# Mixture-of-experts down product of a decoder layer: a form for 32 rows on four column groups

### What is the reference?

```python
def expert_block(args):
    tok, e = args
    gu = t[tok] @ w_gate_up[e] + b_gate_up[e]           # 1024 -> 2048
    gate = jnp.minimum(gu[:, 0::2], SWIGLU_LIMIT)
    up = jnp.clip(gu[:, 1::2], -SWIGLU_LIMIT, SWIGLU_LIMIT)
    act = (up + 1.0) * gate * jax.nn.sigmoid(SWIGLU_ALPHA * gate)
    return act @ w_down[e] + b_down[e]                  # 1024 -> 1024, the down product
```

### What was edited?

A third form, `quarter`, does the down product of 32 rows on four column groups, each with 256 of the 1024 result columns, all in bank 5. The second arm becomes `whole` only where g is present (256 rows), and else `half` for h; q runs as `quarter` behind it. So 96 rows go from `whole` to `half` and `quarter`, 224 rows likewise in their second arm, and 160 rows from `half` to `quarter`. The eviction follows: `take_quarter` has four copies of 32 x 256, and the 64 rows ahead of it two copies of 64 x 512 in place of one of 128 x 1024. A third semaphore of the down product is added, on which the reload of `wd` waits too.

```diff
@@ -1451,7 +1451,7 @@
         s_bias = sem("e_bias")
         s_gu, s_rd, s_g, s_u, s_v, s_sig, s_a, s_aT, s_aTc = ({k: sem(f"e_{n}_{k}") for k in "qghf"} for n in
             ("gate_up", "gate_up_read", "gate", "up", "product", "sigmoid", "act", "actT", "actT_copied"))
-        s_down = [sem(f"e_down{b}") for b in range(2)]
+        s_down = [sem(f"e_down{b}") for b in range(3)]
         s_y, s_sd = sem("e_y"), sem("e_scatter_done")
         s_all = e.dma_sem("e_all_scattered")
         s_yr, s_sum, s_free, s_out = [e.dma_sem(f"f_in{b}") for b in range(NCH)], e.dma_sem("f_sum"), e.dma_sem("f_read"), e.dma_sem("f_stored")
@@ -1507,7 +1507,7 @@
                             hold(sp, e.sp_passed)
                         sp.dma_start(bias[:, :], e.b_gate_up[0][one, :].rearrange("o n -> (o n)").partition_broadcast(P)).then_inc(s_bias, 16)
                         for c in range(NCH):
-                            for b in range(2):
+                            for b in range(3):
                                 sp.wait_ge(s_down[b], CREDIT + NCH * i + c + 1 - NCH)
                                 hold(sp, e.sp_passed)
                             sp.dma_start(wd[:, c, :, :], e.w_down[0][one, c * 256:(c + 1) * 256, :].rearrange("o (p k) n -> p (o k) n", p=P)).then_inc(s_wd[c], 16)
@@ -1713,17 +1713,27 @@
                                     done = dve.tensor_copy(ys[0:P // 2, b, h * 512:(h + 1) * 512], ps[h * P // 2:(h + 1) * P // 2, bank, :])
                             else:
                                 done = dve.tensor_copy(ys[:, b, :].rearrange("p (c n) -> p c n", c=2), ps[:, bank:bank + 2, :])
-                            done.then_inc(s_y, add)
+                            if add:
+                                done.then_inc(s_y, add)
+
+                        def take_quarter(b, row):
+                            for g in range(4):
+                                done = dve.tensor_copy(ys[row:row + P // 4, b, g * 256:(g + 1) * 256], ps[g * P // 4:(g + 1) * P // 4, 5, 0:256])
+                            done.then_inc(s_y, 1)
 
                         def evict(rows):
                             dve.wait_ge(s_sd, CREDIT + i)
-                            first = "f" in ARMS[rows]
-                            if first:
+                            arm = ARMS[rows]
+                            second = int("f" in arm)
+                            if second:
                                 dve.wait_ge(s_down[0], CREDIT + NCH * i + NCH)
-                                take(0, 2, 1 if len(ARMS[rows]) > 1 else 2)
-                            if ARMS[rows] != "f":
+                                take(0, 2, 1 if len(arm) > 1 else 2)
+                            if "h" in arm:
                                 dve.wait_ge(s_down[1], CREDIT + NCH * i + NCH)
-                                take(int(first), 4, 1 if first else 2, halves=rows in (64, 160, 192))
+                                take(second, 4, {"h": 2, "qhf": 0}.get(arm, 1), halves="g" not in arm)
+                            if "q" in arm:
+                                dve.wait_ge(s_down[2], CREDIT + NCH * i + NCH)
+                                take_quarter(second, P // 2 if "h" in arm else 0)
                         by_rows(dve, n, evict)
                 for t in range(NT):
                     yr = wg[:, t % NCH, :, :].rearrange("p (k c) n -> p k (c n)", k=TOPK)
@@ -1877,16 +1887,27 @@
                             whole(0, ("f", 3))
                         with pe.Else():
                             pe.sem_inc(s_down[0], NCH)
+                        def quarter():
+                            r = P // 4
+                            for c in range(NCH):
+                                pe.wait_ge(s_wd[c], CREDIT + 16 * i + 16)
+                                for j in (2 * c, 2 * c + 1):
+                                    for g in range(4):
+                                        mm = pe.matmul(ps[g * r:(g + 1) * r, 5, 0:256], aT[:, j, 192:192 + r], wd[:, c, j % 2, g * 256:(g + 1) * 256],
+                                                       start=(j == 0), stop=(j == JD - 1))
+                                mm.then_inc(s_down[2], 1)
+
                         with pe.If(hash_ > 0):
-                            with pe.If(hasq + hasg > 0):
+                            with pe.If(hasg > 0):
                                 whole(1, ("h", 1))
                             with pe.Else():
                                 half(128, ("h", 1))
                         with pe.Else():
-                            with pe.If(hasq > 0):
-                                half(192, None)
-                            with pe.Else():
-                                pe.sem_inc(s_down[1], NCH)
+                            pe.sem_inc(s_down[1], NCH)
+                        with pe.If(hasq > 0):
+                            quarter()
+                        with pe.Else():
+                            pe.sem_inc(s_down[2], NCH)
 
 
 def program(nc, e):
```

### What does the profiler show before the change?

The page is one execution under the profiler, slowest core; times in us unless marked ns, Lnnn a source line. Parts: engine busy times, 40 slices in busy tenths (PEclk is TensorE's granted clock), DMA queues, the critical chain, the costliest instruction groups (busy, mean ns, idle before and its releaser), DMA issues.

```text
span 3333.2 us, 41670 instructions
## 1 busy us (share of the span) xinstructions
PE 2811.0 (84%) x12040; PEld 1411.4 (42%) x12041; DVE 1159.1 (35%) x2951; ACT 593.0 (18%) x1580; POOL 182.3 (5%) x188
## 2 busy tenths in 40 slices
PE   3499866999978996489999989999999999899891
PEld 1255464666645654134444334433333344344340
DVE  1166603776753663122222222222222222222125
ACT  0022203555542331001000000100001001000010
POOL 0000000000000011000000000000000000000000
PEclk8699957999988996699999999999999999999996
DMA  2623127023011100776655697667786666655946
GB/s 88 218 58 79 45 56 203 11 76 86 14 35 68 58 26 19 267 278 237 221 184 180 229 348 251 222 241 264 284 316 246 250 252 245 247 179 180 339 181 258
DMA packets 294165, 586.66 MB, mean 176 GB/s; under 512 B 80974, under 2 KB 115918, under 8 KB 272568
## 3 DMA queue, kind: packets, MB, share of 16 engines
q1 hardware_dynamic: 254088, 542.64, 46.2%
q0 software_dynamic: 21152, 38.50, 3.5%
q10 hardware_dynamic: 18832, 4.33, 0.6%
HBM read 559.13 MB, written 70.93 MB: 189 GB/s over the span
## 4 chain that ended last, share of the span: by engine, by line
PE 50%; issue 3%; DVE 2%; DMA 2%; ACT 1%; DVEq 0%; ACTq 0%; POOLq 0%; POOL 0%; SPq 0%
PE ps L1776 30%; PE ps L1860 16%; PE ps L1872 2%; PE ps L1749 2%; DVE x L1734 1%; DVE gu L1671 1%; DMA wg<-in_w_gate_up 1%; ACT aT L1585 1%; PE ps L1754 1%; DMA xg<-d_h,src 0%; DMA d_ys<-ys_e,dst 0%; ACT xT_e L1565 0%; DVE gg L1674 0%; DVEq L1465 0%; DMA src<-d_tok 0%
## 5 line engine op out<-in xcount | busy, mean ns | idle before, releaser
L1776 PE MATMUL ps<-wg,xT_e 128*64 128x512 f32 (+2 forms) x4032 | 1036.9, 601 | 34.7 <-issue 30.3
L1776 PEld LDWEIGHTS ps<-wg,xT_e 128*64 128x64 f32 (+2 forms) x4032 | 392.6, 147 | 648.6 <-issue 648.3
L1860 PE MATMUL ps<-w_rows,aT 128*128 128x512 f32 x1152 | 530.1, 615 | 41.4 <-issue 24.3
L1671 DVE TENSOR_TENSOR gu<-ps,bias 64x512 f32<-64x512 f32 (+2 forms) x252 | 173.6, 689 | 661.8 <-PE ps L1776 637.0
L1860 PEld LDWEIGHTS ps<-w_rows,aT 128*128 128x128 f32 x1152 | 220.7, 196 | 311.7 <-issue 287.8
L1607 ACT ACTIVATE ss<-gg 128x256 f32<-128x256 f32 x146 | 60.8, 416 | 1289.4 <-DVE gg L1674 785.6
L1715 DVE COPY ys_e<-ps 128x1024 f32<-128x1024 f32 x36 | 44.1, 1224 | 625.4 <-PE ps L1860 625.4
L419 PE MATMUL ps<-w_in,hT_a 128*128 128x430 f32 x512 | 193.3, 529 | 6.3 <-DVE hT_a L323 6.3
L747 PE MATMUL ps<-ident_t,sc 128*128 128x128 f32 x880 | 150.7, 288 | 31.2 <-ACT sc L813 27.6
L813 ACT ACTIVATE sc<-sc,nm 128x640 f32<-128x640 f32 (+15 forms) x256 | 161.6, 634 | 67.9 <-DVE nm L855 67.9
L1749 PE MATMUL ps<-ident_e,xg 128*128 128x128 f32 x392 | 73.4, 326 | 99.9 <-DMA xg<-d_h,src 44.9
(11 more groups left out here) (294 smaller groups left out, 2548.3 us busy)
## 6 DMA issues: line engine op xcount, KB each, us to landing
wg<-in_w_gate_up SPq DMA_DIRECT2D x128, 2048.0 KB, 8.2
w_rows<-in_w_down SPq DMA_DIRECT2D x128, 1024.0 KB, 7.1
bias<-in_b_gate_up SPq DMA_DIRECT2D x32, 1024.0 KB, 9.8
wg<-d_ys SPq DMA_DIRECT2D x8, 2048.0 KB, 12.7
d_bias<-d_rev SPq DMA_DIRECT2D x1, 10368.0 KB, 41.4
w_in<-in_w_in SPq DMA_DIRECT2D x1, 6880.0 KB
x_a<-in_x POOLq DMA_DIRECT2D x8, 512.0 KB, 4.0
kn<-d_kn SPq DMA_DIRECT2D x8, 512.0 KB
```

The costliest lines, as they stand in the source:

```text
L1671: read = dve.tensor_tensor(gu[part, :], ps[part, BANK[k][j], :], bias[part, cols], ALU.add)
L1776: mm = pe.matmul(ps[g * kind:(g + 1) * kind, BANK[k][j], :], xT[:, kk, t0:t0 + kind], wg[:, j * groups + g, kk, :], start=(kk == 0), stop= ...
L1860: mm = pe.matmul(ps[:, 2 + 2 * b + h, :], aT[:, j, b * P:(b + 1) * P], wd[:, c, j % 2, h * 512:(h + 1) * 512], start=(j == 0), stop=(j == ...
```

### How fast was the old version?

| what | value |
|---|---|
| median of 3 runs | 3337.13 us |
| the profiled execution: own time / span | 3334.95 / 3333.2 us |
| granted TensorE clock, mean over the span | 0.919 of full |
| TensorE busy | 2811.0 us (84%) |
| VectorE / ScalarE busy | 1159.1 / 593.0 us |
| TensorE's share of the chain that ended last | 50% |
| gate-up product (line 1776), busy | 1036.9 us |
| down product `whole` / `half` (lines 1860 / 1872), busy | 530.1 / 85.3 us |
| HBM traffic over the span | 189 GB/s |

### What was predicted before the run?

The prediction took TensorE to set the pace in the expert passes: 68 us saved in the down product, less about 6 us for later weights and about 6 us for branch and starts, leaves about 55 us, so 3282 us, between 3265 and 3308.

### Did it help?

New time over old: 1.0141, so slower.

The change makes the kernel slower. The median goes from 3335.66 us (four runs) to 3378.28 us (3376.1 to 3385.32, four runs); the ratio is 1.0141, with a 95% interval from 1.0108 to 1.0175.

A forecast was written before the change was run, and what follows sets the result against it.

The forecast's parts named there:

- The four column groups run side by side, and a record of 256 columns costs half of one of 512: New 32-row down product: 64 records at half of 0.11 us each, about 3.5 us a use.
- Twenty passes have a segment of 32 rows and change, each by about 3.4 us of down product, 68 us in sum: Down product of passes with 96, 160 or 224 rows: 20 x 3.4 = 68 us saved.
- TensorE sets the pace, so a shorter down product shortens the pass: Expert passes: TensorE hardly waits for weights, 27.0 us of some 1890 us, so a shorter down product should shorten them.
- for a branch more, and weight loads and starts that do not fully hide: Down product: one more branch, and weight loads and starts partly exposed behind a stream half as long; about 6 us lost.
- About 6 us for the next pass's gate-up weights, which have less time to arrive: Start of the next pass: gate-up weights have less time to arrive behind a short 96-row pass; about 6 us lost.
- The longer eviction of the result (six small copies for one) costs nothing: Eviction of the down product: six small copies lie under the next pass's first gate-up unit, costing nothing.
- The way to the slower side: New form: 256-column records cost as much as 512, taking 7 us; branches and later weight releases give 3345 us; chance 0.02.

### Why was the prediction wrong?

**The main cause.** The forecast was a kernel faster by about 55 us (3282 us, at most 3308 us); it became slower, 3378.28 us against 3335.66 us, because the new product of 32 rows ends a pass too fast for TensorE's own instruction stream. Between two passes the stream does 5.3 us of register loads and branches (6.6 to 7.1 us where the next pass has no rows for its first forms) and issues no matmul in that time; it is hidden only while matmuls that it queued before still run. Behind the form of 128 rows, whose matmul records start 0.43 us apart, they ran for 6 to 7 us, and the stretch stayed hidden. At the end of the new form, 0.057 us a record, 20 records were left, good for 1.46 us. So 19 passes out of 32 were followed by a gap of 3.8 to 5.6 us, and the gaps grew from 25.7 to 103.8 us, +78.1 us, more than the 66.5 us that the down product saved. Behind all 19 of these gaps TensorE ran for a while at the lower level of its clock: the 4 us behind one had a granted clock of 0.66 where before they had 1.00, the lower level held for 109.0 us of the gate-up product where before it held for 32.6 us, and that product took 35.6 us more in sum. In all -66.5 + 78.1 + 35.6 - 2.2 = +45 us, the measured difference of the spans (44.7 us). Taking two of the five register loads out of that stretch (one moved to an earlier place in the pass, one replaced by a comparison) gave 40 us back (3378.28 to 3338.53 us). Running the new form ahead of the others, so that a slower form ends each pass, gave 76 us back (3302.38 us): that is 0.9906 of the kernel before, which took 3332.09 us beside it.

**The four column groups run side by side, and a record of 256 columns costs half of one of 512: right.** Forecast 3.5 us, measured 3.66 us a use (1280 records in 73.2 us).

**Twenty passes have a segment of 32 rows and change, each by about 3.4 us of down product, 68 us in sum: right, a little high.** The traces give 63.3 us over these 20 passes, 3.2 us each (66.5 us over all 32).

**TensorE sets the pace, so a shorter down product shortens the pass: this step failed.** The forecast held that a shorter down product would shorten the pass, as TensorE hardly waits. It took a busy TensorE for one limit. It is two, the array and the stream of instructions that feeds it, which also has loads of registers and branches to run. The sum charged the change about 6 us "for a branch more, and weight loads and starts that do not fully hide"; what stood there was 78 us of gaps. The row that could have told was read, and read wrongly: 22.6 us of waits of the gate-up product for "issue", in 10 places, were added to 4.4 us of waits for its weights and the sum called waits for weights. Nine of those places stand behind the half form of 64 rows on two column groups (1.7 to 3.5 us each, 22.3 of the 22.6 us), and one of 0.3 us behind the whole form of 128 rows. It was the price of ending a pass in a fast form, paid 9 times; the change made 15 more passes pay it, and four of the nine pay 3.0 us more each.

**About 6 us for the next pass's gate-up weights, which have less time to arrive: not the reason here.** In the changed kernel TensorE waits once for the gate-up weights, 5.1 us, against 4.4 us before, and at the boundary of the two 224-row passes they had landed at 1658.0 us, 27 us before the product started. The effect is real but lay behind the gaps: with the new form run first the same wait came 7 times, 21.5 us in sum, of which the changed kernel had 5.1 us.

**The longer eviction of the result (six small copies for one) costs nothing: nothing speaks against it.** With the same six copies the kernel took 3302.38 us once the order of the forms was changed. That was not measured by itself.

**The way to the slower side, given a chance of 0.02, was named by the wrong mechanism.** It asked for a record of 256 columns as dear as one of 512, and 3345 us. The records were cheap, and that was the trouble: with the same 32 rows on two column groups of 512 columns their product took 7.04 us in place of 3.66 us, and that made the kernel 16 us faster (3362.58 us), since the gap behind fell from 3.84 to 0.86 us and the gate-up product took 36.6 us less in sum.

**The clock was in no term of the sum.** The gate-up stretch of a pass behind a gap of 3.83 us or more took up to 2.9 us longer; with two register loads less, and most gaps at 2.4 us or less, the sum of these stretches fell from 1079.4 to 1056.0 us, and with the new form run first, and most gaps at 1.8 us or less, to 1048.9 us. The Trainium skill, TensorE: Matmul & The Clock Gate, Part 1, says that the default state is throttled and that activity releases it. The trace agrees: the lower clock, 0.66 over 4 us, stands right behind a gap of 3.84 us in which TensorE was idle.

### What carries over to other kernels?

Ahead of shortening a stretch on a busy engine, list what its instruction stream has to do behind it (register loads, branches, waits), and set that time against the work still queued when the stream gets there: a gap opens where the queue is shorter. Small waits for "issue" are to be sorted by what stands ahead of them, as ten of them can be one rule that the change is about to apply everywhere. Where forms of different pace run one after the other, let a slow one stand last, ahead of the loop's branch, or load the registers at another place, and measure it (here about 24 of 62 us came back where the load then stood and behind it); and look at the clock behind any gap, as its fall cost nearly half as much again as the gaps here (35.6 and 78.1 us).

### What did the runs show of the hardware?

- A register load in TensorE's stream takes 0.30 us, and about 0.78 us from one to the next with its arithmetic and its range check. Two of them less shortened a gap by 1.57 us; five of them and the branches make a stretch of 5.3 us without a matmul between two passes, here called the tail.
- At the end of the new form (32 rows on four column groups), whose records come 0.057 us apart, the stream came to the tail with 20 matmul records not yet started, in each of the 19 cases; each has its weight load, so about 40 instructions (an estimate), worth 1.46 us. With the 32 rows on two column groups, whose records come 0.22 us apart, it was 18 records, worth 4.4 us, and a tail of 5.3 us left a gap of 0.86 us. The lead is thus nearer to a count than to a time, and its worth follows the pace of the matmuls. The Trainium skill, Advanced Engine Details and Errata, Engine Queue Depths, gives TensorE a queue of 64, "complicated with tiling"; the estimate of 40 lies below that, and these are matmuls on column groups.
- A stream that must wait for data in the middle of a form (the turn of the activations' last part) has no more than the rest of the form queued: 12 to 14 records at the half form's end, 2.9 to 3.6 us, against 18 records and 4.4 us in the same form without a turn.
- Four column groups of 256 columns and 32 rows take a record each 0.057 us, or 3.66 us for 64 records, with no idle time between them.
